# Feed-forward weights fetched as pairs of slots: rows of 16 KiB instead of 8 KiB

**Profile.** The page is one execution under the profiler, slowest core; times in us unless marked ns, Lnnn a source line. Parts: engine busy times, 40 slices in busy tenths (PEclk is TensorE's granted clock), DMA queues, the critical chain, the costliest instruction groups (busy, mean ns, idle before and its releaser), DMA issues.

```text
span 672.4 us, 6485 instructions; the slowest of 8 cores (605.7 to 672.4 us)
## 1 busy us (share of the span) xinstructions
PE 606.1 (90%) x2818; PEld 269.0 (40%) x2818; DVE 109.7 (16%) x194; ACT 90.4 (13%) x152; POOL 6.0 (1%) x16
## 2 busy tenths in 40 slices
PE   6999999999998999999998999997788787787885
PEld 5868454458543334575532333322122122221221
DVE  4463735301202001121100100000000000000001
ACT  2023626012205112100001000000000000000000
POOL 0000000000000000000000000000000000000000
PEclk9999999989999999999999799999999999999999
DMA  7999535999899999999999999999999999999994
GB/s 283 420 420 367 217 125 224 423 417 420 337 411 421 421 423 420 421 420 420 421 421 420 422 421 423 419 421 422 421 421 422 420 422 422 420 421 422 422 421 177
DMA packets 37515, 262.36 MB, mean 390 GB/s; under 512 B 4200, under 2 KB 4208, under 8 KB 6384
## 3 DMA queue, kind: packets, MB, share of 16 engines
q1 hardware_dynamic: 36144, 256.71, 92.7%
q0 software_dynamic: 1056, 4.73, 1.8%
q10 hardware_dynamic: 288, 0.52, 0.2%
HBM read 261.41 MB, written 0.53 MB: 390 GB/s over the span
## 4 chain that ended last, share of the span: by engine, by line
PE 63%; DMA 33%; ACT 2%; DVE 0%; SPq 0%; issue 0%; DVEq 0%
PE ps L495 25%; DMA ring<-in_w_down 12%; DMA ring<-in_w_up 12%; PE ps L504 11%; PE ps L539 5%; DMA gla_area<-in_w_up 4%; DMA gla_area<-in_w_down 4%; PE ps L605 4%; PE ps L805 2%; PE ps L788 2%; PE ps L685 2%; PE ps L591 2%; PE ps L687 2%; PE ps L517 1%; PE ps L598 1%; DMA ring<-in_w_in 1%
## 5 line engine op out<-in xcount | busy, mean ns | idle before, releaser
L495 PE MATMUL ps<-ring,h 128*64 128x512 f32 x408 | 96.7, 609 | 13.5 <-DMA ring<-in_w_up 13.5
L504 PE MATMUL ps<-ring,gla_area 128*64 128x512 f32 x352 | 81.1, 598 | 8.7 <-DMA ring<-in_w_down 6.6
L495 PE MATMUL ps<-ring,gla_area 128*64 128x512 f32 x256 | 58.8, 598 | 3.3 <-DMA ring<-in_w_down 2.7
L495 PEld LDWEIGHTS ps<-ring,h 128*64 128x64 f32 x408 | 27.4, 138 | 78.4 <-issue 50.0
L504 PEld LDWEIGHTS ps<-ring,gla_area 128*64 128x64 f32 x352 | 23.5, 136 | 60.8 <-issue 39.3
L1379 DVE TENSOR_SCALAR stage<-ps,stat 128x512 f32<-128x512 f32 x8 | 6.0, 750 | 247.6 <-PE ps L495 247.6
L1093 ACT ACTIVATE gla_area<-ps 128x512 f32<-128x512 f32 x8 | 4.8, 597 | 259.4 <-PE ps L517 259.4
L539 PE MATMUL ps<-h_all,ring 128*128 128x256 f32 x128 | 31.6, 409 | 3.5 <-DMA ring<-in_w_in 3.5
L495 PEld LDWEIGHTS ps<-ring,gla_area 128*64 128x64 f32 x256 | 17.0, 136 | 37.7 <-issue 28.7
L504 PE MATMUL ps<-gla_area 128*64 128x512 f32 x120 | 27.4, 597 | 2.9 <-DMA gla_area<-in_w_down 2.2
L539 PEld LDWEIGHTS ps<-h_all,ring 128*128 128x128 f32 x128 | 26.1, 206 | 9.0 <-issue 5.1
(11 more groups left out here) (252 smaller groups left out, 534.2 us busy)
## 6 DMA issues: line engine op xcount, KB each, us to landing
ring<-in_w_up SPq DMA_DIRECT2D x39, 1024.0 KB, 27.1
ring<-in_w_down SPq DMA_DIRECT2D x32, 1024.0 KB, 27.3
ring<-in_w_in SPq DMA_DIRECT2D x28, 1024.0 KB, 14.0
ring<-in_xk SPq DMA_DIRECT2D x13, 1024.0 KB, 21.4
gla_area<-in_w_down SPq DMA_DIRECT2D x13, 1024.0 KB, 27.2
ring<-in_xq SPq DMA_DIRECT2D x12, 1024.0 KB, 14.5
ring<-in_xv SPq DMA_DIRECT2D x12, 1024.0 KB, 23.3
ring<-in_w_out SPq DMA_DIRECT2D x11, 1024.0 KB, 20.7
```

Source lines behind the costliest of these rows:

```text
L495: mm = pe.matmul(ps[c * TOK:(c + 1) * TOK, bank, :], rows(kk), slot(s)[:, HALF * kk + c, :], start=start and kk == 0, stop=stop and kk == ...
L504: mm = pe.matmul(ps[c * TOK:(c + 1) * TOK, Y_BANK[k] + b, :], rows, slot(s)[:, HALF * b + c, :], start=start, stop=stop, tile_position=(0, ...
```

**Starting point.**

| | before |
|---|---|
| median of 3 runs | 674.21 us (673.86 to 674.57) |
| profiled execution: its own time | 674.37 us |
| span of the profiled core (core 2) | 672.4 us |
| spans of cores 0, 2, 4, 6 | 669.1, 672.4, 670.3, 671.0 us |
| spans of cores 1, 3, 5, 7 | 605.7 to 605.9 us |
| PE busy | 606.1 us, 90% |
| DMA, mean over the span | 390 GB/s, 262.36 MB |
| chain that ended last | PE 63%, DMA 33%, ACT 2% |

**Task.**

```python
D_MODEL, SEQ, D_FF = 2048, 256, 8192

h = rmsnorm(x, norm_ff_pre[l])
ff = jnp.square(jax.nn.relu(h @ w_up[l])) @ w_down[l]
x = x + rmsnorm(ff, norm_ff_post[l])
```

**Modification.** For the slots 112 to 237 (`DOUBLE_FROM` to `DOUBLE_TO`) the host lays two consecutive slots side by side, so that a partition's row is 16 KiB. One transfer of 2 MiB fills two buffers that are neighbours in memory, and both halves are waited for by the semaphore of the first. A pair of buffers is refilled once both of its slots have been used. The last two slots stay single. To make pairs, `gate_w` becomes a fourteenth block of the ring; one lent buffer (`LRU_KEPT`) has no neighbour and holds no double. The loop of the odd cores, which fills the ring, runs 25 times instead of 27 over 14 blocks instead of 13.

```diff
@@ -28,7 +28,7 @@
 UNIT = HALF * CPB
 RING = 13
 EPS = 1e-6
-AWAKE = 27
+AWAKE = 25
 
 A_HEADS, A_KV, A_DIM, WINDOW, N_BUCKETS = 8, 2, 128, 128, 32
 A_GROUP = A_HEADS // A_KV
@@ -97,19 +97,38 @@
 SPANS += [(b, FIRST["xv"], len(SLOTS)) for b in (*H_LENT, TMP_LENT)] + [(b, FIRST["xv"] + 9, len(SLOTS)) for b in LRU_LENT]
 SPANS += [(CTX_LENT, FIRST["xo"] + 1, len(SLOTS))]
 
+
+
+DOUBLE_FROM, DOUBLE_TO = FIRST["w_up"], len(SLOTS) - 2
+NEIGHBOURS = [(b, b + 1) for b in range(0, RING, 2)] + [LRU_LENT, H_LENT, (TMP_LENT, CTX_LENT), GLA_FREED]
+
+def is_double(s):
+    return DOUBLE_FROM <= s < DOUBLE_TO
+
 def place_slots():
     free = [(after, b, end) for b, after, end in SPANS]
-    fills, places = [0] * BUFFERS, []
+    fills, places, buffer_of = [0] * BUFFERS, [], []
     for s in range(len(SLOTS)):
         free = [f for f in free if s < f[2]]
+        if is_double(s):
+
+            if (s - DOUBLE_FROM) % 2 == 0:
+                ready = {b: after for after, b, end in free if end == len(SLOTS)}
+                after, two = min((max(ready[b] for b in two), two) for two in NEIGHBOURS)
+                free = [f for f in free if f[1] not in two] + [(s + 2, b, len(SLOTS)) for b in two]
+                fills[two[0]] += 1
+                places += 2 * [(two[0], fills[two[0]], after)]
+                buffer_of += two
+            continue
         after, b, end = min(free)
         free.remove((after, b, end))
         fills[b] += 1
         places.append((b, fills[b], after))
+        buffer_of.append(b)
         free.append((s + 1, b, end))
-    return places
-
-PLACES = place_slots()
+    return places, buffer_of
+
+PLACES, BUFFER_OF = place_slots()
 LAST_LENT_SLOT = max(s for s, (b, _, _) in enumerate(PLACES) if b in LRU_LENT and s < FIRST["xq"])
 
 def worker_constants(worker):
@@ -169,7 +188,7 @@
             return ctx.enter_context(nc.semaphore(name))
 
 
-        ring = sb("ring", [P, RING, KPS, NB])
+        ring = sb("ring", [P, RING + 1, KPS, NB])
         early, late = sb("early", [P, N_EARLY]), sb("late", [P, N_LATE])
         h_all = sb("h_all", [P, KC, SEQ])
         lru_area, gla_area = sb("lru_area", [P, 6192]), sb("gla_area", [P, 10880])
@@ -180,9 +199,10 @@
         stat = sb("stat", [P, 32])
         rs_tok = sb("rs_tok", [P, TT + 1])
         rs_all = sb("rs_all", [P, SEQ])
-        gate_w = sb("gate_w", [P, 4, C_BLKS, P])
         lam_t = sb("lam_t", [P, 6, 8])
         rs_own = rs_tok[:, TT:TT + 1]
+
+        gate_w = ring[:, RING].rearrange("p c n -> p (c n)").rearrange("p (a g j) -> p a g j", a=4, g=C_BLKS)
         a_mx, a_nm, a_es, a_den = (stat[:, A_ROWS * i:A_ROWS * (i + 1)] for i in range(4))
         y_sq, m_ss, m_rt, x_nm, x_den = (stat[:, 16 + 2 * i:18 + 2 * i] for i in range(5))
         rs_y, n_sq, rs_n = (stat[:, 26 + i:27 + i] for i in range(3))
@@ -255,13 +275,20 @@
 
         halves = h_all.rearrange("p k n -> p (k n)").rearrange("p (b c n) -> p b c n", b=2, c=KPS)
         lru_slots = lru_area[:, 0:3 * KPS * NB].rearrange("p (b c n) -> p b c n", b=3, c=KPS)
-        buffers = [ring[:, b] for b in range(RING)] + [gate_w.rearrange("p a g j -> p (a g j)").rearrange("p (c n) -> p c n", c=KPS)]
+        buffers = [ring[:, b] for b in range(RING)] + [ring[:, RING]]
         buffers += [lru_slots[:, b] for b in (2, 0, 1)] + [halves[:, b] for b in range(2)]
         cross_slots = gla_area[:, 0:4 * KPS * NB].rearrange("p (b c n) -> p b c n", b=4, c=KPS)
         buffers += [cross_slots[:, b] for b in range(4)]
 
         def slot(s):
-            return buffers[PLACES[s][0]]
+            return buffers[BUFFER_OF[s]]
+
+        def two_slots(b):
+            flat = {LRU_LENT[0]: lru_area, H_LENT[0]: h_all.rearrange("p k n -> p (k n)"), TMP_LENT: gla_area,
+                    GLA_FREED[0]: gla_area[:, 2 * KPS * NB:]}.get(b)
+            if flat is None:
+                flat = ring.rearrange("p b c n -> p (b c n)")[:, b * KPS * NB:]
+            return flat[:, 0:2 * KPS * NB]
 
         ps = ctx.enter_context(nc.psum_tensor("ps", [P, 8, NB], F32))
 
@@ -409,6 +436,8 @@
         def _(sp):
             def load_slot(s):
                 b, _, after = PLACES[s]
+                if is_double(s) and (s - DOUBLE_FROM) % 2:
+                    return
                 if after:
 
                     sp.wait_ge(slots_used, after)
@@ -419,7 +448,10 @@
 
                     sp.wait_ge(x_scores, 2)
                 name, i = SLOTS[s]
-                sp.dma_start(slot(s).rearrange("p c n -> p (c n)"), t[name][i]).then_inc(landed[b], 16)
+                if is_double(s):
+                    sp.dma_start(two_slots(b), t["doubles"][(s - DOUBLE_FROM) // 2]).then_inc(landed[b], 16)
+                else:
+                    sp.dma_start(slot(s).rearrange("p c n -> p (c n)"), t["singles"][s - DOUBLE_TO] if s >= DOUBLE_TO else t[name][i]).then_inc(landed[b], 16)
 
             def load_x(i):
                 sp.dma_start(x_raw[:, 4 * i:4 * i + 4, :].rearrange("p k n -> p (k n)"), t["x"][i]).then_inc(x_landed[i], 16)
@@ -437,7 +469,7 @@
             sp.dma_start(ed.rearrange("p a e n -> p (a e n)"), t["masks"]).then_inc(masks_landed, 16)
             for s in range(4, 8):
                 load_slot(s)
-            sp.dma_start(gate_w[:, :, :, :].rearrange("p a g j -> p (a g j)"), t["gate_w"]).then_inc(gatew_landed, 16)
+            sp.dma_start(ring[:, RING].rearrange("p c n -> p (c n)"), t["gate_w"]).then_inc(gatew_landed, 16)
             for s in range(8, len(SLOTS)):
                 load_slot(s)
 
@@ -1420,6 +1452,10 @@
         "w_up": np.concatenate([pack_pair(w["w_up"], HALF * NB * j, HALF * NB * j + NB) for j in range(UPS)]),
         "w_down": np.concatenate([pack_chunks(w["w_down"][:cut])] + [pack_pair(w["w_down"][cut:], *u) for u in units]),
     }
+    ff = np.stack([shared[name][i] for name, i in SLOTS[DOUBLE_FROM:]])
+    del shared["w_up"], shared["w_down"]
+    n = DOUBLE_TO - DOUBLE_FROM
+    shared["doubles"], shared["singles"] = ff[:n].reshape(n // 2, 2, P, -1).transpose(0, 2, 1, 3).reshape(n // 2, P, -1), ff[n:]
     shared = {name: np.ascontiguousarray(v) for name, v in shared.items()}
     gates = np.stack([a["lru_wa"][0], a["lru_wx"][0]]).transpose(3, 0, 1, 2, 4)
     shared["gate_w"] = np.ascontiguousarray(gates.reshape(P, -1))
```

**Estimate beforehand.** The prediction took the DMA transfer rate in the feed-forward part to bound the kernel, with PE having room. It summed 674.2 - 5 (packets) + 0.9 (end) = 670.1 and said 670.3 us, range 666.8 to 674.2.

**After the run.** New time over old: 0.9927, so faster.

| | before | after |
|---|---|---|
| median | 674.05 us (673.86 to 674.57, 4 runs) | 669.47 us (668.28 to 669.66, 4 runs) |
| ratio, 95% interval | | 0.9927 (0.991 to 0.9944) |
| profiled execution: time, span | 674.37, 672.4 us | 669.33, 667.4 us |
| spans of cores 0, 2, 4, 6 | 669.1, 672.4, 670.3, 671.0 us | 666.9, 667.0, 664.6, 667.4 us |
| DMA, mean over the span | 390 GB/s | 393 GB/s |

The account below looks back on a forecast made before the run.

Parts of the forecast that it names:

- What bounds the kernel: Feed-forward part: the transfer rate sets the time, 2.49 us a slot at 421 GB/s; PE, at 1.96 us, has room.
- The price of a packet: Feed-forward transfers: each packet costs an engine 5 to 15 ns; halving them saves 3 to 8 us, 5 us taken.
- Which packets cost it: Feed-forward transfers: nine packets a slot and engine, eight rows and one tiny, cost 45 to 135 ns; the change halves that.
- The end: After the last double lands, PE has four slots to do, 7.8 us where it had 6.9: 0.9 us more.
- The order of issue: First doubles: issued one or two slots later at little cost; with 27.3 us to land, the engines shouldn't run dry.
- The other side: Packets nearly free or long rows split again; coarser buffer release and later end remain: 675.3 us, no separate chance given.

**Why the prediction was right, and where it missed.**

The forecast was 670.3 us in a range of 666.8 to 674.2, faster by over 0.2%; measured were 669.47 us against 674.05 us. The main cause: each DMA engine spends about 9.1 ns on every packet beyond its bytes, the same for packets of 4, 8 and 16 KiB, and the feed-forward part is bound by the DMA engines. A row of 16 KiB in place of two of 8 KiB saves an engine eight packets for two slots, 0.073 us, and 63 pairs of slots make 4.6 us.

- **What bounds the kernel** (the rate of the transfers in the feed-forward part, with PE having room): right. The DMA share is 1.01 in each late stretch before and after, and the rate went from 421 to 428 GB/s. What the engines gained went through to the end.
- **The price of a packet** (5 to 15 ns, estimated from one stretch of 10 us with short rows mixed in; 3 to 8 us in all, of which 5 us was taken): right in kind and nearly in size. Two slots in rows of 16, 8 and 4 KiB (the last two by kernels that kept the transfers of 2 MiB and shortened only the rows) take 4.906, 4.979 and 5.125 us; both steps give 9.1 ns. The term measures 4.6 us. That the estimate came so near is in part luck. It read a loss of 0.15 us and some ten more packets an engine out of 20 to 30 us. The DMA view of that stretch in the kernel before has 128 rows of under 8 KiB beside the tiny packets (197 less 69):

```profile
DMA packets 637, 4.15 MB, mean 415 GB/s; under 512 B 69, under 2 KB 69, under 8 KB 197
```

In rows of 8 KiB the 4.15 MB would have been some 60 packets fewer, four an engine; these would have made the price nearly 40 ns. And the 415 GB/s are one core's: the other workers have 417 and 418 in the same 10 us, of which one large packet an engine is already 3%.
- **Which packets cost it**: this step of the prediction was loose. It counted nine packets a slot, eight large and one tiny, at one price. The tiny one costs nothing that shows: with transfers of 2 MiB but rows of 8 KiB, which halves the transfers and the tiny packets but not the large ones, the kernel took 674.14 us against 673.78 us before, and transfers of 1 MiB with rows of 8 KiB in the changed buffers took 673.78 us. Making transfers larger brought nothing; only the longer rows did.
- **The end** (0.9 us more, since PE would have four slots to do behind the last double, at 1.96 us each): the term that was mis-sized. One slot by itself takes 1.96 us in the trace, but two in a row take 3.65 us and the last four 7.10 us, not 7.8. By the traces the tail grew by 0.26 us.
- **The order of issue** (the first doubles go out one or two slots later, and the engines don't run dry): right. The rate is 426 GB/s in 320 to 360 us, where the first doubles arrive, with a DMA share of 1.01. The prediction took the 27.3 us under way to be what covers this; how little would have been enough there was not tried. Late in the feed-forward part 50.1 us were under way after the change. With that cut back to 25.6 us (from slot 168 on) the kernel still took 669.57 us, so the depth of the queue had no part in the gain.
- **The other side** (packets next to free, or long rows split again, and a coarser release of buffers that costs; 675.3 us): none of these. 500 to 600 us had 5142 large packets before and 2614 after, and the kernel with the changed buffers and their release but the old transfers took as long as the kernel before, 673.78 us.

The sum with the measured terms is 674.05 - 4.6 + 0.26 = 669.7 us, against 669.47 us. In the forecast a gain taken 0.4 us too large and an end taken 0.6 us too long nearly cancelled.

The Trainium skill has the ceiling beside it: DMA: Bandwidth & Descriptors, "Where 436 GB/s comes from", puts the 16 ports at 435.2 GB/s. Taking the 9.1 ns off here leaves 4.906 - 0.073 = 4.833 us for 131072 bytes of one engine, 27.1 GB/s, or 434 GB/s for 16, an estimate from the measured times. So these traces agree with that figure, and 428 GB/s is within 2% of it. The same page, "Why small descriptors are slow (HBM only)", tells of a fixed overhead for each packet; the runs here show one also at rows of 4 to 16 KiB, where it is still worth 0.7% of a kernel.

**What to carry to other kernels.**

Where the DMA engines are busy all the time and other engines wait, look at bytes per packet, not only at bytes per transfer: half the packets gave 1.5% of the rate here, and half the transfers gave nothing. The gain from a doubling falls by half each time (409, 421, 428 GB/s for rows of 4, 8 and 16 KiB), so there is little left to win behind 16 KiB: at 9.1 ns, rows of 32 KiB would save four more packets for two slots, 0.036 us, or about 2.3 us in all (an estimate; not run). A coarser last transfer costs what the consumer needs for the extra piece back to back, less what it used to wait; keeping the last two slots single held that to 0.26 us by the traces.

**What the runs showed of the hardware that was not expected.**

When each pair of slots came by two transfers of 64 partitions, with rows of 16 KiB as in the change, the profiled execution moved 218 GB/s with every DMA engine busy, against 428 GB/s by transfers into 128 partitions. The kernel took 949 us (median of 888 to 971), and some cores were less slowed than others, down to 790.8 us.

The depth of the queue in time depended on the rows: with the issue of transfers never held back on purpose, 26.7 us were under way with transfers of 1 MiB and rows of 8 KiB, 23.9 us with 2 MiB and rows of 4 KiB, 33.2 us with 2 MiB and rows of 8 KiB, and 50.1 us with 2 MiB and rows of 16 KiB. Why was not tried. At equal rows it did not move the rate: 421 GB/s with 26.7 and 33.2 us, 428 GB/s with 25.6 and 50.1 us.

The 16 engines don't end together. Windows of the changed kernel near its end, core 6 (length; PE, PEld, DVE, ACT, POOL busy; granted clock; DMA share; GB/s):

```profile
652.00:654.00 2.00, 0.78 (x4) 0.00 (x0) 0.00 (x0) 0.00 (x0) 0.00 (x0) 1.00 0.97 406
654.00:655.00 1.00, 0.89 (x5) 0.41 (x7) 0.00 (x0) 0.00 (x0) 0.00 (x0) 1.00 0.71 295
655.00:656.00 1.00, 1.00 (x8) 0.49 (x6) 0.00 (x0) 0.00 (x0) 0.00 (x0) 1.00 0.61 254
656.00:657.00 1.00, 1.00 (x8) 0.36 (x5) 0.00 (x0) 0.00 (x0) 0.00 (x0) 1.00 0.55 229
657.00:658.00 1.00, 1.00 (x7) 0.35 (x5) 0.00 (x0) 0.00 (x0) 0.00 (x0) 1.00 0.45 188
658.00:660.00 2.00, 2.00 (x12) 0.82 (x10) 0.00 (x0) 0.00 (x0) 0.00 (x0) 1.00 0.01 4
```

The DMA share falls over some 4 us instead of dropping at once. From 656 to 658 us it is 0.55 and 0.45, which fits some eight engines that are done while the others still have rows of the last slots; the rows don't name the engines. The kernel before ended alike (0.57 in 660 to 662 us, 0.12 in 663 to 664 us), and its last matmuls, which waited for the last slot, began at 664.28 us, when the share had reached 0. Whether this spread could be used was not tried.
